# The second output projection in alternating pairs of chunks of two units

### What does this kernel compute?

```python
for i in range(DEPTH):                       # DEPTH = 2
    hn = _rmsnorm(h, norm_g[i])
    if i % 2 == 0:
        ...                                  # two convolution mixers, gates
        out = concatenate([y_a, y_b]) @ w_out_even[j]
    else:
        u, z = split(hn @ w_in_odd[j])
        y_c = pooled_and_mapped(u) * pool_scale[j]
        out = (y_c * silu(z)) @ w_out_odd[j]         # 1024 x 1024
    h = h + out
    pe = p[i] @ ple_proj[i]
    h = h + pe * sigmoid(h @ ple_gate[i])            # 1024 x 1024
y = _rmsnorm(h, final_norm_g)
```

### Which lines change?

In both phases the items of the second output projection are listed in alternation, two chunks of unit a and two of unit b, which read the same piece, in place of all of a and then all of b. In the second phase the sample's items (`oa[8:]`) are listed behind the last pair. The squares of the next unit (`x`) are listed at new places among them.

```diff
@@ -137,14 +137,15 @@
         oa, ob = block("O", 1)
         ga, gb = block("G", 1)
-        P += oa
+
+        pairs = lambda n, m: [it for c in range(n, m) for it in oa[2 * c:2 * c + 2] + ob[2 * c:2 * c + 2]]
         if more:
             x = [("X", a + 2, n) for n in range(4)]
-            P += ob[:3] + x[:2] + ob[3:5] + x[2:] + [("X", S, n) for n in range(2)] + ob[5:] + [("N", a + 2, 0), ("N", S, 0)] + weave(ga, norm(S, 0))
+            P += pairs(0, 2) + x[:2] + pairs(2, 3) + x[2:] + [("X", S, n) for n in range(2)] + pairs(3, 4) + [("N", a + 2, 0), ("N", S, 0)] + weave(ga, norm(S, 0))
             nx = norm(a + 2, 0)
             P += gb[:2] + [("N", a, 2)] + norm(a, 2) + gb[2:5] + nx[:3] + gb[5:6] + nx[3:6] + gb[6:7] + nx[6:] + gb[7:]
         else:
-            P += ob + ga + gb[:1] + [("N", a, 2), ("N", S, 2)] + weave(gb[1:], norm(a, 2)) + norm(S, 2) + [("N", b, 2)] + norm(b, 2)
+            P += pairs(0, 4) + oa[8:] + ga + gb[:1] + [("N", a, 2), ("N", S, 2)] + weave(gb[1:], norm(a, 2)) + norm(S, 2) + [("N", b, 2)] + norm(b, 2)
     return P
```

### Where does the old version spend its time?

The page is one execution under the profiler, slowest core; times in us unless marked ns, Lnnn a source line. Parts: engine busy times, 40 slices in busy tenths (PEclk is TensorE's granted clock), DMA queues, the critical chain, the costliest instruction groups (busy, mean ns, idle before and its releaser), DMA issues.

```text
span 765.7 us, 12268 instructions; the slowest of 8 cores (754.7 to 765.7 us)
## 1 busy us (share of the span) xinstructions
PE 689.0 (90%) x4080; PEld 323.5 (42%) x4080; DVE 434.0 (57%) x729; ACT 325.2 (42%) x526; POOL 62.0 (8%) x118
## 2 busy tenths in 40 slices
PE   2899999969999999996579988999799999999991
PEld 0344444424444444444224444554445454545540
DVE  1634146764579763476253313488655889853566
ACT  4523345244654224755153323633546442323562
POOL 1020000101010110012000000000000100101000
PEclk9999999989999999998799999999999999999996
DMA  8958672627382765449837485336151807484106
GB/s 175 216 101 153 124 144 43 97 41 110 48 119 36 116 138 100 80 81 207 235 104 134 83 158 93 56 56 164 22 90 22 145 1 150 40 129 76 36 1 247
DMA packets 38573, 79.88 MB, mean 104 GB/s; under 512 B 5072, under 2 KB 19024, under 8 KB 38480
## 3 DMA queue, kind: packets, MB, share of 16 engines
q0 software_dynamic: 16416, 47.82, 39.1%
q1 hardware_dynamic: 21040, 29.18, 14.3%
q10 hardware_dynamic: 1056, 2.10, 0.8%
HBM read 103.56 MB, written 11.08 MB: 150 GB/s over the span
## 4 chain that ended last, share of the span: by engine, by line
PE 67%; DVE 14%; DMA 7%; issue 5%; ACT 3%; SPq 1%; DVEq 1%; ACTq 0%
PE bank L711 13%; PE bank L732 12%; PE bank L691 11%; PE bank L636 8%; PE bank L662 7%; PE bank L652 3%; PE bank L705 3%; PE bank L721 3%; DMA X<-glus 3%; DMA X<-glu 2%; PE bank L623 2%; PE bank L611 2%; PE bank L748 2%; DVE big L974 2%; DVE hbf L974 2%
## 5 line engine op out<-in xcount | busy, mean ns | idle before, releaser
L691 PE MATMUL bank<-ycat,ring 128*128 128x512 bf16 x512 | 116.7, 387 | 14.2 <-DVE ycat L919 12.8
L711 PE MATMUL bank<-hbf,ring 128*128 128x512 bf16 x512 | 120.9, 379 | 0.0
L662 PE MATMUL bank<-hbf,ring 128*128 128x512 bf16 x512 | 112.4, 379 | 0.0
L1174 POOL DMA_DIRECT2D ring<-wts x76 | 40.8, 539 | 549.2 <-PE bank L662 140.0
L732 PE MATMUL bank<-hbf,ring 128*128 128x512 bf16 x384 | 84.5, 379 | 0.0
L691 PEld LDWEIGHTS bank<-ycat,ring 128*128 128x128 bf16 x512 | 50.4, 99 | 78.7 <-issue 23.7
L662 PEld LDWEIGHTS bank<-hbf,ring 128*128 128x128 bf16 x512 | 49.4, 98 | 61.0 <-issue 2.5
L711 PEld LDWEIGHTS bank<-hbf,ring 128*128 128x128 bf16 x512 | 49.8, 98 | 59.3
L1065 DVE SCALAR_TENSOR_TENSOR dts<-et,bank 128x512 f32<-128x512 f32 x68 | 46.5, 684 | 43.8 <-ACT et L871 32.2
L776 ACT ACTIVATE hbf<-big 128x512 bf16<-128x512 f32 x64 | 39.9, 629 | 73.5 <-DVE big L934 73.4
L934 DVE TENSOR_TENSOR big<-bank,big 128x512 f32<-128x512 f32 x64 | 43.4, 688 | 44.6 <-PE bank L691 44.6
(11 more groups left out here) (146 smaller groups left out, 735.8 us busy)
## 6 DMA issues: line engine op xcount, KB each, us to landing
ring<-wts POOLq DMA_DIRECT2D x76, 512.0 KB, 7.4
X<-glu SPq DMA_DIRECT2D x64, 135.0 KB, 5.3
big<-xp SPq DMA_DIRECT2D x6, 1024.0 KB, 10.2
y_p<-big SPq DMA_DIRECT2D x8, 512.0 KB, 4.6
small<-wts POOLq DMA_DIRECT2D x24, 128.0 KB, 7.5
X<-glus SPq DMA_DIRECT2D x16, 152.0 KB, 8.9
pT<-pp POOLq DMA_DIRECT2D x8, 256.0 KB, 8.8
big<-xp POOLq DMA_DIRECT2D x4, 512.0 KB, 14.4
```

The lines of the kernel that those rows point to most:

```text
L662: ins = pe.matmul(out, lhsT=wv[n // 2][:, k, col:col + 128], rhs=b.hbf[:, k, 0:T], start=(k == 0), stop=(k == 7))
L691: ins = pe.matmul(out, lhsT=wv[c // 2][:, k, c0:c0 + 128], rhs=b.ycat[:, k, 0:T], start=(n == 0), stop=(n == 7))
L711: ins = pe.matmul(out, lhsT=wv[c // 2][:, k, c0:c0 + 128], rhs=b.hbf[:, k, 0:T], start=(k == 0), stop=(k == 7))
L1174: e.dma_start(out=ring[n % NSLOT][:], in_=src).then_inc(sem, 16)
```

### How long did it take before?

| | before |
|---|---|
| time, median of 3 runs (lowest to highest) | 766.99 us (765.65 to 767.55) |
| the profiled execution's own time; its span | 767.26 us; 765.7 us |
| spans of the 8 cores | 754.7 to 765.7 us |
| PE, DVE, ACT, POOL busy share | 90%, 57%, 42%, 8% |
| PE busy in 270 to 304 us (projection, first phase) | 34.00 of 34.00 us |
| PE busy in 675 to 706.4 us (projection, second phase) | 31.35 of 31.40 us |
| PE busy in 706.4 to 735 us (gate block, second phase) | 28.60 of 28.60 us |

### What was predicted before the run?

The prediction took TensorE to set the time around the change, with the new order moving only waits. It summed 767.0 + 5.7 (pause) + 0.7 (clock) = 773.4 us, between 770.8 and 776.0 us.

### Did it help?

The edit cost 0.96% of the run time.

| | before | changed kernel |
|---|---|---|
| time, median of 4 runs (lowest to highest) | 766.64 us (765.65 to 767.55) | 774.03 us (772.34 to 775.48) |
| ratio, 95% interval | | 1.0096 (1.0071 to 1.0121) |
| profiled execution: own time; span | 767.26 us; 765.7 us | 773.57 us; 772.0 us |
| PE, DVE, ACT, POOL busy share | 90%, 57%, 42%, 8% | 90%, 56%, 42%, 8% |

What follows compares the result with a forecast made beforehand.

Steps and rivals of the forecast that it cites:

- the place of the sample's two projection items: Second phase: listed last, the two items (together 3.74 us) alone give up the four ring slots, delaying the gate pieces.
- Nothing to gain or lose in the first phase: First phase: products ready soon enough, gate pieces already landing before needed, so loading them earlier shortens no wait.
- The pause of 5.5 to 6.3 us: Ahead of the second phase's gate block: TensorE waits for the first gate piece, issued about 0.6 us after release, landing 6.8 to 7.6 us later.
- the 10 us of the prediction: Kernel before, last phase: the first gate piece was said to go out some 10 us before its first use.
- A clock loss of 0.7 us, an estimate: Second phase, gate block: the pause may also lower TensorE's granted clock, taken as costing 0.7 us.
- the one taken as a model: An earlier 7.4 us of almost no work, after which granted clock was 0.54 for 4 us, a loss of 1.8 us.
- Nothing behind gives it back: Behind the second phase's pause: none of the lost time is recovered, because the tail waits on TensorE.
- The sum: Whole kernel: 767.0 us before plus 5.7 us and 0.7 us for clock gives 773.4 us.
- a forecast of 6.4 us in all: The predicted loss for the whole kernel, made of the terms 5.7 us and 0.7 us for clock.
- The strongest case for not slower: Earlier first-phase gate pieces and squares start the second phase some 7 us sooner, giving 766.5 us; faster 0.02, within 0.3% 0.04.

### Why was the prediction right?

The main cause of the loss is the place of the sample's two projection items, as the prediction said. Each of them reads two of the four weight pieces, so listed last they are the last readers of all four, no ring slot is given up before them, and all four gate pieces are issued together when the projection is nearly over. TensorE then stands still for 5.0 to 6.9 us on every core until the first of them lands, and works the next 4 us or so at a reduced clock. With the sample alone moved to the end, and no alternation, the kernel took 1.012 (1.0084 to 1.0156) of the time before; with the alternation kept and the sample in the middle, 0.9977 (0.9958 to 0.9995).

- **Nothing to gain or lose in the first phase.** The trace bears this out for TensorE from the projection to the gate block: 29.80 us from the first projection matmul to the first gate matmul, before and after, though the first gate piece is issued about 10 us earlier. With that and the second phase's alternation, but the sample in the middle, the kernel gained 0.23% (0.05 to 0.42%), some 1.8 us. On the traces 0.65 us of them can be placed: from the start of the second phase's projection to TensorE's last matmul it was 76.96 us in place of 77.61 us (mean of the cores), mostly in shorter waits at the very end. The rest is not located.
- **The pause of 5.5 to 6.3 us.** Measured 5.0 to 6.9 us, mean 5.95 us, and 6.67 us on the slowest core. The landing time was read rightly for the slowest core (6.8 us forecast, 6.7 us measured). What was mis-sized is the time from the release to the issue. The forecast took 0.6 us from the row of the second of the four gate issues. The first gate issue of this phase came later behind its release: on the slowest core the first sample item ended at about 702.5 us (700.62 + 3.74 / 2) and the issue began at 704.09 us, 1.6 us behind. The trace before had the same in its first gate issue, at 697.74 us, 1.7 us behind the chunk that released it, and so 8.7 us before its first use and not the 10 us of the prediction. The row of the first issue was the one to read.
- **A clock loss of 0.7 us, an estimate.** This was the term most in error. The first two gate chunks took 6.24 us in place of 4.32 us on the mean of the cores, a loss of 1.92 us, and 2.64 us on the slowest core. The granted clock was still 1.00 in the first 4 us of the pause, 0.70 in the next and 0.50 in the 4 us behind. The loss sits nearly whole in the work behind the pause, so a shorter pause than the one taken as a model (7.4 us, which cost 1.8 us) did not make it smaller. Nor did it follow the pause's length from core to core: the shortest pause, 4.97 us, had the largest loss, 2.9 us, and one of 6.43 us the smallest, 1.0 us. With 24 unused matmuls in the pause the chunks took 4.31 to 4.32 us on every core. The Trainium skill states under "TensorE: Matmul & The Clock Gate", Part 1: The HAM clock gate, that the throttled rate is the default state and activity releases it; the trace agrees, with 0.50 granted behind the pause and 1.00 where matmuls filled it.
- **Nothing behind gives it back.** Nearly, but not quite. From the first gate matmul to TensorE's last one it was 46.34 us before (mean of the cores), 47.66 us after, and 45.75 us with the pause filled, so 0.6 us of waits that the kernel before had in its tail are gone. In the kernel before TensorE waited 2.8 us for two squares of ScalarE ahead of its last matmuls, after it 2.4 us; this is part of those 0.6 us.
- **The sum.** On the mean of the cores 5.95 us of pause and 1.92 us of clock, less 0.6 us in the tail, make 7.3 us: the stretch from the start of the second phase's projection to TensorE's last matmul went from 77.61 to 84.92 us. The measured medians, which go by the slowest core, are 7.4 us apart, but that the two agree is in part luck. On the slowest core of the profiled executions the stretch grew by 8.6 us (77.82 to 86.42 us), and its projection began 2.0 us sooner (672.99 in place of 674.99 us). The mean span of all cores rose by 5.7 us only (760.4 us in 19 executions before, 766.2 us in four after). So one to two us came back outside this stretch, which the forecast had put at nothing, and they made up for a part of what it had too small, the late issue and the clock. That is why a forecast of 6.4 us in all came within 1 us of the 7.4 us measured.
- **Where the one to two us came from is open.** The other two kernels with the alternation show the same sign: with the sample in the middle the stretch changed by -0.65 us and the mean span by -1.3 us, with the pause filled by +5.3 and +4.3 us. With the sample alone moved, and no alternation, it was +7.6 and +8.2 us. So the new order of the first phase may give about 1 us, but the mean span scatters by 0.7 us or more from one execution to the next, and the traces show no wait that explains it.
- **The strongest case for not slower** was that the earlier gate pieces and squares of the first phase would start the second phase some 7 us sooner. Nothing of that size came: the kernel that kept the alternation and lost only the sample's place at the end gained some 1.8 us. In the profiled executions the projection of the second phase began at 670.0 us before, at 667.7 us in the changed kernel and at 670.7 us with the sample in the middle (means of the cores, each from its own first instruction).

### What carries over to other kernels?

Where the order of a list decides when a ring slot is given up, look at who reads each piece last before looking at who computes what: a small item that touches every piece (here 3.74 us of work) holds the whole ring if it stands last, and the next stage then begins with one full load time. Put such an item where later work can cover the load, as the run with the sample in the middle did. And price a pause of TensorE with the slow matmuls behind it, which here added a third to it (1.92 to 5.95 us).

### What did the runs show of the hardware?

- In the second phase the first gate issue of POOL began 1.6 to 1.7 us behind the matmul that released it, on the slowest core of each of the five kernels; later ones began 0.6 to 0.7 us behind. The length of the wait ahead of it is not the reason: 1.6 us followed on a wait of 15.5 us (sample in the middle), and in the first phase of the kernel before 0.7 us on one of 16.7 us. The profile gives "issue" as what ended the idle time, so the cause is not seen.
- Four pieces issued within 2.1 us landed 6.7 to 12.5 us after their own issues on the slowest core, that is one about every 2.5 us ((12.5 + 1.6 - 6.7) / 3). So, by this estimate, some 4 us of the first one's 6.7 us is not transfer at that rate.
- In the changed kernel the first piece landed after 5.0 to 5.2 us on four of the cores and after 6.1 to 7.0 us on the other four, one of each kind in every pair of cores 0 and 1, 2 and 3, 4 and 5, 6 and 7. The longer pause, 6.3 to 7.2 us against 5.0 to 5.5 us, fell to the core of the pair that came to it later by its own time, in all twelve pairs of the three kernels with a pause. So the slowest core pays more for such a pause than the mean. That the two cores of a pair hold each other up would fit this; no run here shows it.
- The Trainium skill's "DMA: Bandwidth & Descriptors", Anatomy of one DMA, gives a fixed 2.0 us plus the bytes at 436 GB/s for a load issued by GpSimd. By that a piece of 512 KB would land in about 3.2 us, or in 4.4 us if the 1 MB that it takes up as float32 in HBM counts (estimates by that page). The traces differ: the first piece took 5.0 to 7.0 us with all eight cores loading at once, and the measurement decides.
